# Queries and keys by quadrants: rotary dimensions of all heads in one chunk

**Profiler page.** The page is one execution under the profiler, slowest core; times in us unless marked ns, Lnnn a source line. Parts: engine busy times, 40 slices in busy tenths (PEclk is TensorE's granted clock), DMA queues, the critical chain, the costliest instruction groups (busy, mean ns, idle before and its releaser), DMA issues. The chain is left out here.

```text
span 1539.4 us, 28456 instructions
## 1 busy us (share of the span) xinstructions
PE 1455.4 (95%) x11110; PEld 1372.7 (89%) x11110; DVE 970.0 (63%) x1365; ACT 588.9 (38%) x828; POOL 125.1 (8%) x167
## 2 busy tenths in 40 slices
PE   5999999878999899999999999997899998999998
PEld 5999999657978799999999999995688787999998
DVE  5666647886755456666456665578866464766643
ACT  4333434233534243333443334341444342433332
POOL 3000000432001110000000000006210010000000
PEclk8999999889999999999999999998999999999999
DMA  8655455336558647555465555452474666565543
GB/s 248 175 165 170 160 164 156 105 109 218 173 176 284 225 128 205 166 167 161 151 165 163 164 165 170 158 165 82 146 245 137 235 217 233 142 166 168 170 155 104
DMA packets 311104, 263.84 MB, mean 171 GB/s; under 512 B 7209, under 2 KB 293417, under 8 KB 310987
## 3 DMA queue, kind: packets, MB, share of 16 engines
q1 hardware_dynamic: 291346, 203.14, 44.0%
q0 software_dynamic: 13776, 48.97, 9.0%
q10 hardware_dynamic: 5896, 10.54, 2.2%
HBM read 254.65 MB, written 8.56 MB: 171 GB/s over the span
## 5 line engine op out<-in xcount | busy, mean ns | idle before, releaser
L1366 PE MATMUL pairs<-h_hi,w_hi 128*128 128x288 f32 x1824 | 543.5, 298 | 13.4 <-DVE h_lo L882 7.1
L1366 PE MATMUL pairs<-h_lo,w_hi 128*128 128x288 f32 x1824 | 542.8, 298 | 0.0
L1366 PE MATMUL pairs<-h_hi,w_lo 128*128 128x288 f32 x1824 | 540.2, 296 | 0.0
L879 DVE TENSOR_TENSOR w_lo<-raw_weights,w_hi 128x1024 fp32r<-128x1024 f32 (+1 forms) x388 | 449.9, 1201 | 134.7 <-ACT w_hi L645 133.2
L645 ACT ACTIVATE w_hi<-raw_weights 128x1024 fp32r<-128x1024 f32 (+1 forms) x388 | 381.6, 1031 | 287.5 <-PE pairs L1366 270.1
L1366 PEld LDWEIGHTS pairs<-h_hi,w_hi 128*128 128x128 f32 x1824 | 346.2, 190 | 18.1 <-issue 10.9
L1366 PEld LDWEIGHTS pairs<-h_lo,w_hi 128*128 128x128 f32 x1824 | 345.9, 190 | 0.4
L1366 PEld LDWEIGHTS pairs<-h_hi,w_lo 128*128 128x128 f32 x1824 | 345.9, 190 | 0.0
L1366 PE MATMUL pairs<-g_lo,w_hi 128*128 128x288 f32 x704 | 208.3, 296 | 0.0
L1366 PE MATMUL pairs<-g_hi,w_hi 128*128 128x288 f32 x704 | 207.4, 295 | 0.0
L1366 PE MATMUL pairs<-g_hi,w_lo 128*128 128x288 f32 x704 | 207.3, 294 | 0.0
(11 more groups left out here) (265 smaller groups left out, 1518.3 us busy)
## 6 DMA issues: line engine op xcount, KB each, us to landing
raw_weights<-in_w_ffn_in SPq DMA_DIRECT2D x176, 512.0 KB
raw_weights<-in_w_ffn_out SPq DMA_DIRECT2D x32, 1024.0 KB
raw_weights<-in_w_in SPq DMA_DIRECT2D x18, 1024.0 KB
mem_kv<-in_cache_mem_k POOLq DMA_DIRECT2D x16, 1024.0 KB, 5.8
raw_weights<-in_w_ckv SPq DMA_DIRECT2D x16, 1024.0 KB
raw_weights<-in_w_ffn_out SPq DMA_DIRECT2D x16, 768.0 KB
raw_weights<-in_w_out SPq DMA_DIRECT2D x8, 1024.0 KB
raw_weights<-in_w_cq SPq DMA_DIRECT2D x8, 1024.0 KB
```

The lines of the kernel that those rows point to most:

```text
L879: return dve.tensor_tensor(out, in0, in1, op)
L1366: return pe.matmul(out, lhsT, rhs, start=start, stop=stop, **kw)
```

**Old kernel.**

| what | value |
|---|---|
| time, median of 3 runs (lowest, highest) | 1539.02 us (1535.39, 1541.84) |
| the profiled execution: its time, its span | 1541.15 us, 1539.4 us |
| TensorE busy | 1455.4 us, 95% |
| VectorE busy | 970.0 us, 63% |
| ScalarE busy | 588.9 us, 38% |
| GpSimd busy | 125.1 us, 8% |
| mean HBM traffic | 171 GB/s |

**Task.**

```python
def mixer_groups(h, pos0, ...):                    # h: 256 prompt tokens, 8 x 4 sample tokens
    z = h @ p['w_in']                              # 1024 -> 2304 columns
    y_pool = pool_mix(z[..., :256], ...)
    y_conv = conv_mix(z[..., 256:512], z[..., 512:768], ...)   # 31 taps
    q = partial_rope(rms_norm(z[..., 768:1280].reshape(bsz, t, 4, 128), p['att_q_norm']), pos)
    k = partial_rope(rms_norm(z[..., 1280:1792].reshape(bsz, t, 4, 128), p['att_k_norm']), pos)
    v = z[..., 1792:].reshape(bsz, t, 4, 128)      # rope turns the first 32 of 128 dimensions
    ...
    y_att = moba_attend(q, k_all, v_all, pos0)     # samples: 256 past keys out of a paged cache
    return concatenate([y_pool, y_conv, y_att]) @ p['w_out'], ...

def decoder_layer(x, ...):                         # two layers
    x = x + 0.5 * swiglu_ffn(rms_norm(x, ...), ...)
    x = x + mixer_groups(rms_norm(x, ...), ...)
    x = x + memory_attend(rms_norm(x, ...), ...)   # q normed per head of 256 dimensions
    return x + 0.5 * swiglu_ffn(rms_norm(x, ...), ...)
```

**Patch.** The weights of q and k are loaded by rows (four chunks of the model dimension, 512 columns) and split into high and low parts in another order of columns: chunk j then holds dimensions 32j to 32j+31 of all four heads, each head in its own quadrant of 32 partitions, so chunk 0 holds the rotary dimensions of all heads. q is summed in both pairs of the ring at once, k in the four fixed banks. The squares' sums come out in quadrants, one product for q and one for k spreads the roots, and one for each swaps the rotary halves. The prompt's scores are four products of 32 rows each per head; the samples' q and k are turned back to one head per bank. Copies of tokens and of transposed probabilities move from VectorE to ScalarE. The ring's order changes with it: `win(8)` comes before the scores. The cross attention's head sums and roots also go by quadrants.

```diff
-MIX_ORDER = (["state_in"] + ["win"] * 6 + ["qk_stat", "win"] + ["qk_root"] * 4 + ["win"] + ["rope"] * 2 + ["att_k"] + ["rope"] * 2 + ["att_s", "att_k", "att_s"]
-             + ["att_k"] * 2 + ["win"] + ["att_k"] * 2 + ["att_pt"] * 2 + ["att_k"] * 2 + ["tok"] * 3 + ["pool", "state_out"]
-             + ["att_o"] * 2 + ["pw", "att_so"])
-WIN_COLUMNS = (1, 2, 3, 4, 5, 6, 0, 7, 8)
+MIX_ORDER = (["state_in"] + ["win"] * 2 + ["q"] * 2 + ["win", "qk_stat", "win", "att_k", "win", "att_k"] + ["att_s"] * 2 + ["att_k"] * 4
+             + ["att_pt"] * 2 + ["att_k"] * 2 + ["tok"] * 3 + ["pool", "state_out"] + ["att_o"] * 2 + ["pw", "att_so"])
+WIN_UNITS = (("cols", 1), ("cols", 2), ("q", 0), ("q", 1), ("k", 0), ("k", 1), ("cols", 0), ("cols", 7), ("cols", 8))
...
+        def parts(u, half, n):
+            if not by_quadrants(u):
+                return [slice(half * n, half * n + n)]
+            return [slice(half * n + k * ATT_W, half * n + (k + 1) * ATT_W) for k in range(2)]
+        def laid_out(tile, u, s):
+            cols = tile[:, u % 2, s]
+            return cols.rearrange("p (j h r) -> p h j r", h=HEADS, j=QUADS) if by_quadrants(u) else cols
...
 ScalarE
-                    copy(w_hi[:, u % 2, s], raw[:, u % 2, s]).then_inc(hi_ready, half_inc(u, half))
+                    for s in parts(u, half, n):
+                        last = copy(laid_out(w_hi, u, s), loaded(raw, u, s))
+                    last.then_inc(hi_ready, half_inc(u, half))
...
+                        for j in range(2):
+                            t = TURNS["att_pt"][j]
+                            act.wait_ge(acc_ready, passed(L, 0, t))
+                            copy(probs_t[:, 2 * j:2 * j + 2, :], G[:, t % 2, :, 0:384]).then_inc(acc_free, 1)
...
+                for c in range(3):
+                    copy(k_tok[0:n, c, :].rearrange("p (h j r) -> p j h r", h=HEADS, j=QUADS), G[0:n, t % 2, 0, :].rearrange("p (j h r) -> p j h r", j=QUADS, h=HEADS))
+                    act.activation(v_tok[0:n, c, :], G[0:n, t % 2, 1, :], ACT.Copy).then_inc(toks_taken, 1)
...
 VectorE
-                for place, j in enumerate(ROPE_ORDER):
-                    pair = acc(L, TURNS["rope"][place])
-                    turned = z[0:ROPE_DIM, 2 * j:2 * j + 2, :]
-                    free(tt(rope_tmp[0:ROPE_DIM, :, :], pair[0:ROPE_DIM, :, 0:T], sin2, ALU.mult))
-                    tt(turned, turned, cos2, ALU.mult)
-                    tt(turned, turned, rope_tmp[0:ROPE_DIM, :, :], ALU.add).then_inc(z_done, 1)
+                for j in range(QUADS):
+                    for g, name in enumerate(("att_q_norm", "att_k_norm")):
+                        c = QUADS * g + j
+                        ins = stt(z[:, c, :], z[:, c, :], par(L, name, j), M[:, OUTS + g, 0:T], ALU.mult, ALU.mult)
+                    if j == 0:
+                        ins.then_inc(z_normed, 1)
+                turned = ap(z, 0, [[QUADS * T, 2], [1, T]])
+                tt(rope_tmp[:, :, :], M[:, 0:2, 0:T], sin2, ALU.mult)
+                tt(turned, turned, cos2, ALU.mult)
+                tt(turned, turned, rope_tmp[:, :, :], ALU.add).then_inc(z_done, 1)
+                free(scaled(v_t[:, 2:4, :], win(8, 14, 16)[:, :, 0:T]))
...
 TensorE
+                q_banks = [take(L, TURNS["q"][j // 2])[:, j % 2, 0:T] for j in range(QUADS)]
+                four_chunks(2, q_banks, True)
+                four_chunks(3, q_banks, False)
+                k_banks = [M[:, j, 0:T] for j in range(QUADS)]
+                four_chunks(4, k_banks, True)
+                four_chunks(5, k_banks, False)
+                win(6)
...
+                for j in range(QUADS):
+                    for g in range(2):
+                        ins = mm(pair[quadrant(g), 0, 0:T], cc("heads"), qk_squares[:, QUADS * g + j, :], j == 0, j == QUADS - 1)
...
+                for g in range(2):
+                    ins = mm(M[:, OUTS + g, 0:T], to_quadrants(g), qk_rms[quadrant(g), :])
...
+                for g in range(2):
+                    ins = mm(M[:, g, 0:T], cc("swap"), z[:, QUADS * g, :])
+                win(8)
+                att_turned(1)
+                for g in range(2):
+                    for j in range(QUADS):
+                        for hd in range(HEADS):
+                            ins = mm(M[quadrant(j), hd, g * TS:(g + 1) * TS], ident[quadrant(hd), quadrant(hd)], z[quadrant(hd), QUADS * g + j, SEQ:T])
+                for q0, at_q, keys in ((0, 0, P), (P, P, SEQ)):
+                    for j in range(QUADS):
+                        for hd in range(HEADS):
+                            ins = mm(pairs[hd // 2][:, hd % 2, at_q:at_q + keys], z[quadrant(hd), j, q0:q0 + P], z[quadrant(hd), QUADS + j, 0:keys],
+                                     j == 0, j == QUADS - 1)
...
 cross attention
-                            ins = mm(pair[0:KD, 0, 0:T], into_row(k // 2), squares[:, k, :], k == 0, k == KD - 1)
+                        for d in range(2):
+                            for hd in range(HEADS):
+                                ins = mm(pair[quadrant(hd), 0, 0:T], into_row(0), squares[:, 2 * hd + d, :], d == 0, d == 1)
```

More of the change, by code:

```diff
@@ L56 @@
 _at = 0
[L57 removed]
+for _name, _n in (("ident", P), ("causal", P), ("own", TS), ("pick", 33), ("heads", 32), ("inv_win", 2), ("inv_first", 2 * max(WINDOWS)), ("cos", T), ("sin", T), ("swap", P), ("spread", P)):
     COLS[_name] = (_at, _at + _n)
@@ L101 @@
 assert N_TURNS % 2 == 0
-ROPE_ORDER = (0, 2, 1, 3)
+QUADS = ATT_W // 128
 FIRST = 0
+WIN_USED = {2: 8, 4: 9, 5: 10}
+WIN_TURN = {0: 0, 1: 1, 6: 2, 7: 3, 8: 4}
+USED = 19
 UNIT = 2048
@@ L285, in trunk_kernel @@
         r_ready, pool_in, y_rounded = sem("r_ready"), sem("pool_in"), sem("y_rounded")
+        keys_scaled, roots_spread, rope_turned, sample_turned, toks_taken = (
+            sem(n) for n in ("keys_scaled", "roots_spread", "rope_turned", "sample_turned", "toks_taken"))
         v_used, kt_half, score_done = sem("v_used"), sem("kt_half"), sem("score_done")
@@ L314, in ap, with into_row, quadrant, from_row @@
             return bass.AP(tensor=full.tensor, offset=full.offset + offset, ap=[[full.ap[0][0], parts], *dims])
[L316 to L323, removed]
+        def into_row(e):
+            at_e = COLS["pick"][0] + 1 - e
+            return const[:, at_e:at_e + 32]
+        def quadrant(g):
+            return slice(32 * g, 32 * g + 32)
+        def from_row(g, e):
+            return ap(const, COLS["ident"][0] + 32 * g + e, [[0, P]], 32, 32 * g)
+        def to_quadrants(g):
+            return cc("spread")[quadrant(g), :]
         def conv_new(c):
@@ L396, in release, with by_quadrants, loaded @@
                     if q < 2:
-                        return "unit", 2 * m + q + (8 if name == "f2out" else 0)
+                        return "unit", 2 * m + q + (11 if name == "f2out" else 0)
                     return "turn", TURNS[name][m]
+            if UNITS["win"] <= prev < UNITS["win"] + 9:
+                n = prev - UNITS["win"]
+                if n in WIN_USED:
+                    return "unit", WIN_USED[n]
+                return "turn", TURNS["q"][1] if n == 3 else TURNS["win"][WIN_TURN[n]]
             name = [n for n in UNITS if UNITS[n] <= prev and (n.startswith("f") or n in ("win", "wout", "cq", "ckv", "co"))][-1]
             return "turn", TURNS[name][prev - UNITS[name]]
+        def by_quadrants(u):
+            return 2 <= u % N_UNITS - UNITS["win"] <= 5
+        def parts(u, half, n):
+            if not by_quadrants(u):
+                return [slice(half * n, half * n + n)]
+            return [slice(half * n + k * ATT_W, half * n + (k + 1) * ATT_W) for k in range(2)]
+        def loaded(tile, u, s):
+            cols = tile[:, u % 2, s]
+            return cols.rearrange("p (h j r) -> p h j r", h=HEADS, j=QUADS) if by_quadrants(u) else cols
+        def laid_out(tile, u, s):
+            cols = tile[:, u % 2, s]
+            return cols.rearrange("p (j h r) -> p h j r", h=HEADS, j=QUADS) if by_quadrants(u) else cols
         def chunks_of(u):
@@ L444, in load_params @@
                 src = a[name]
+                if name in ("att_q_norm", "att_k_norm"):
+                    for l in range(DEPTH):
+                        four = bass.AP(tensor=src.tensor, offset=src.offset + l * DH, ap=[[32, QUADS], [0, HEADS], [1, 32]])
+                        eng.dma_start(param_rows[r:r + n, l, :].rearrange("j (h r) -> j h r", h=HEADS), four).then_inc(landed, 16)
+                    continue
                 if name == "conv_dw_w":
@@ L488, in ffn_out, with win @@
                         load(L, 0, UNITS[name] + 3 * m + n, v[L, m, :, 8 * n:8 * n + nk, :], nk)
+            def win(L):
+                by_cols = a["w_in"].rearrange("l (k p) (m c) -> l m p k c", p=P, c=256)
+                for n, (kind, m) in enumerate(WIN_UNITS):
+                    if kind == "cols":
+                        load(L, 0, UNITS["win"] + n, by_cols[L, m])
+                    else:
```

(139 more changed lines are left out.)

98 lines of the change are left out of this document (50 added, 48 removed).

**After the run.** The edit saved 1.8% of the run time.

| | before | after |
|---|---|---|
| time, median (lowest to highest), 4 runs each | 1538.68 us (1535.39 to 1541.84) | 1512.4 us (1510.47 to 1514.54) |
| ratio, 95% interval | | 0.9819 (0.9801 to 0.9838) |
| span of the profiled execution | 1539.4 us | 1511.3 us |
| TensorE, VectorE, ScalarE busy | 1455.4, 970.0, 588.9 us | 1422.3, 942.2, 600.4 us |

The account below looks back on a forecast made before the run. The prediction held the mixer bound by a chain of small products and vector work, with VectorE binding. Gains of 15 us (mixer) and 2 us (cross attention) per layer, less new waits, made 32 us: 1507 us, 8 in 10 within 1489 to 1526.

Parts of the forecast that it names:

- VectorE binds in the chain before the scores, and some 12 us per layer of rotary arithmetic go: Mixer, root products to key scores: VectorE limits; three rotary operations on 128 partitions, 0.75 us each, save some 12 us.
- the wait of 4.80 us that it put down to ScalarE's queue: Layer 0 mixer, between first root product and first key scores: TensorE was said to wait 4.80 us for ScalarE's queue.
- The fewer root and swap products of TensorE save about 3.5 us each per layer: Mixer chain: root products go from 16 instructions to 4, rotary products likewise, saving about 3.5 us each.
- Scores in row quadrants might run one after another: Mixer prompt scores: row quadrants running in turn would take four times 2.93 us a pair, 18 us more over both layers.
- strongest rival: Mixer: serial row-quadrant scores cost 18 us, the softmax wait eats the rest, ending at 1547 us; no separate chance given.
- The unit moved ahead no longer fills the wait for the softmax, which costs 3 to 5 us: Mixer: win(8), moved ahead, leaves the softmax wait unfilled, where eight taps precede the normalisation; 3 to 5 us lost.
- The copies moved to ScalarE take 5 us per layer from VectorE: Mixer: moving probability and token copies to ScalarE relieves VectorE of about 5 us, judged by the operations' size.
- 15 us gained in the mixer per layer and 2 in the cross attention, 32 us in all: Both layers: 15 us from the mixer and 2 from cross attention per layer, a little less for new waits; 1507 us.
- the sample turns: Mixer: 32 extra turns of the samples were counted against the gain, at about 2 us.

**Why the prediction came out as it did.**

**The main cause of the measured outcome** is the rotary arithmetic that VectorE no longer does between the root products (which spread the roots of the norms over the partitions) and the prompt's scores in the mixer. Twelve rotary operations per layer on 32 partitions became three on 128, at the same time each: 27.7 us over both layers became 6.6. With nine more such operations per layer, and nothing else changed, the kernel took 1530.2 us instead of 1512.4; the mixer, which the change had shortened by 20.6 us, was 17.1 us longer again. The second cause is the cross attention's head sums: in column quadrants they take 1.18 us per layer instead of 4.05, and with them and their roots put back alone the stretch from them to the second memory unit was 6.3 us longer over both layers and the kernel took 1522.0 us. Against these, VectorE's taps behind the scores lost 3.6 us per layer, since they now run beside GpSimd's work. The parts put back one by one add up to more than the gain (rotary operations 18, head sums 11 and copies 4 us by the ratios, against 28), so they are not to be read as shares. No run put back the hand-overs between TensorE and VectorE that went with the smaller count, eight turns of the ring per layer, or held the clock; what they gave beside the rotary operations stays open.

Step by step:

- *VectorE binds in the chain before the scores, and some 12 us per layer of rotary arithmetic go.* Right: 10.5 us per layer went (27.7 to 6.6 over two). Put back at 6.8 us per layer, nine operations moved the start of the key scores by 12.5 and 13.3 us and the end of the mixer by 9.7 and 7.4 us. Two things went with them: the next four tap instructions took 3.9 us instead of 2.0, and the scores ran at a granted clock of 0.60 instead of 1.00 in layer 0, 4.70 us instead of 2.90; what lowered the clock is not shown. VectorE bound there even more than the prediction read: the wait of 4.80 us that it put down to ScalarE's queue ended with VectorE's copy of the first pair's scores (322.96 to 323.37 us), behind which ScalarE hands its turn on; ScalarE's own copy had ended at 319.8.
- *The fewer root and swap products of TensorE save about 3.5 us each per layer.* This step failed as far as it was put to the test. With both issued four times each, TensorE did 4.4 us more of them in layer 0 (1.46 us of roots, 2.91 us of swaps) and the kernel took 1512.35 us, as without. The key scores came 6.3 us later there; 3.5 us came back in TensorE's wait for the softmax, which fell from 5.7 to 2.2 us because VectorE's taps ahead of it, no longer beside GpSimd, took 7.56 us instead of 11.16, and the rest came back behind it, in a stretch with a granted clock of 0.95 instead of 0.86. So these products cost nothing where other things made up for them; that they are free wherever they stand is not shown.
- *Scores in row quadrants might run one after another.* They did not. The Trainium skill, page "TensorE: Matmul & The Clock Gate", section "Part 3: Packing small matmuls — row/col tiling", has products in distinct row groups of 32 run at the same time. The trace agrees: the 64 score instructions of all four heads took 2.90 us together at a granted clock of 1.00, where before, one product to a score, a pair of heads took 1.58 us at that clock. The prediction's strongest rival, four times 2.93 us, therefore did not come. Its price was also mis-added: three times 2.93 us more for each of two pairs are 35 us over both layers, not 18, and the 2.93 us were taken at a granted clock of 0.50.
- *The unit moved ahead no longer fills the wait for the softmax, which costs 3 to 5 us.* The wait came, 5.7 and 4.9 us, but the eight taps (16 instructions) that it waits for took 11.2 us instead of 7.56, for which the prediction had no term. And it is next to no cost: with four taps moved behind the normalisation it fell from 10.6 to 2.0 us over both layers and the kernel took 1511.4 us, because VectorE came straight from the taps to the samples' softmax, and TensorE waited 7.3 us instead of 2.5 for the tokens that are copied behind that. With the unit put back in its old place the kernel took 1509.2 us, no slower.
- *The copies moved to ScalarE take 5 us per layer from VectorE.* Their size was about right (1.8 us of probabilities and 4.1 us of tokens in layer 0 of the kernel before), their worth was not: back on VectorE they cost some 4 us in both layers together, at the edge of the measurement. They stand behind the scores.
- *15 us gained in the mixer per layer and 2 in the cross attention, 32 us in all.* By the medians 26 us came. The mixer gave 10.3 us per layer and the cross attention 2.9. Within the mixer term errors stand on both sides: the 7 us for the TensorE products and some 3 of the 5 us for the copies were not found, the 3 to 5 us set against it for the wait were next to no cost, and the sample turns took 0.75 us instead of 2. That the sum, 1507 us, came so close to 1512.4 us is in part luck.

**What to carry to other kernels.**

Where two engines alternate in a chain, put work back on each of them alone before giving both a share of the gain: here TensorE's products, put back to the old number, cost nothing, and VectorE's operations cost most of the mixer's gain. A layout that puts the same dimensions of all heads on all 128 partitions pays on the engine whose operations cost the same on 32 partitions as on 128. A long wait in a list of waits is a place to look, not a cost: move what causes it and see whether another takes its place. Work that moves earlier meets other engines' work: look whether the same instructions still take as long, as the 16 tap instructions here went from 7.56 to 11.16 us.

**What the runs showed of the hardware that was not expected.**

- VectorE's time did not go by the partitions: 743 ns at 32 x 576 and 750 ns at 128 x 576 for the product with one operand in PSUM.
- The rotary operations whose operands both lie in SBUF took 1224 and 1500 ns on average before, those with one in PSUM 743, at the same size, while GpSimd was busy for 56.9 of the 74.8 us of the two stretches. The Trainium skill, page "SBUF — State Buffer", section "🔬 SBUF: two separate sides", has a VectorE operation with two inputs in SBUF and a GpSimd operation that reads SBUF exclude each other for a whole instruction; the trace agrees as far as it goes: the operations with a PSUM operand lie between 735 and 747 ns, those with two in SBUF reach 2779 ns. The taps, which have all operands in SBUF, show the same: 16 of them took 7.56 us after GpSimd's last operation and 11.16 us when they overlapped 7.1 us of its work. A run without GpSimd's work was not made.
